# Weighted expert rows: rows stationary with features on the partitions, and the final weight multiplied before the factor

## What was changed

The v rows become stationary, cut into 8 chunks of 128 features, and `weighted` (32 columns) moves. All 32 picks add up in one bank, with the features on the partitions, where the gated add reads it: the two copies and the fold are left out. At the end the residual is multiplied by the final norm's weight after its squares are taken and before the factor is waited for, and by the factor last.

```diff
             for j in range(PICKS):
                 ...
                 pe.wait_ge(v_landed[j % V_SLOTS], 16 * (j // V_SLOTS + 1))
-                rows = slice(j % GROUPS * OWN, (j % GROUPS + 1) * OWN)
-                for half in range(2):
-                    ins = nc.tensor.matmul(acc_banks[half][rows, :], weighted[:, j, :], v_rows[:, j % V_SLOTS, 512 * half:512 * (half + 1)],
-                                           start=(j < GROUPS), stop=(j >= PICKS - GROUPS))
+                for c in range(DC):
+                    ins = nc.tensor.matmul(bank[1][:, c * OWN:(c + 1) * OWN], cut_cols(v_rows[:, j % V_SLOTS, :], c), weighted[:, j, :],
+                                           start=(j + c == 0), stop=(j == PICKS - 1 and c == DC - 1))
                 ins.then_inc(s["v_used"], 1)
-            pe.wait_ge(s["acc_set"], 2)
-            fold(bank[3], acc_sb, range(DC)).then_inc(s["folded"], 1)
             sum_own(OWN)
...
             log_exp_tables()
-            act.wait_ge(s["v_used"], PICKS)
-            nc.scalar.activation(acc_sb[:, 0:512], acc_banks[0][:, :], ACT.Copy).then_inc(s["acc_set"], 1)
             factors(own_features)
...
             dve.wait_ge(s["v_used"], PICKS)
-            nc.vector.tensor_copy(acc_sb[:, 512:1024], acc_banks[1][:, :]).then_inc(s["acc_set"], 1)
-            dve.wait_ge(s["folded"], 1)
-            add_gated(bank[3], gate_f)
+            add_gated(bank[1], gate_f)
             dve.wait_ge(s["own_resid_set"], 2)
             own_squares(own_resid, 1)
+            step(nc.vector.tensor_tensor(own_resid[:, :, :], own_resid[:, :, :], over_tokens(vcols("final"), DC), ALU.mult))
             dve.wait_ge(s["rstd_set"], 10)
-            step(nc.vector.tensor_tensor(result[:, :, :], own_resid[:, :, :], over_chunks(rstd[:, 0:OWN], DC), ALU.mult))
             settle()
-            nc.vector.tensor_tensor(result[:, :, :], result[:, :, :], over_tokens(vcols("final"), DC), ALU.mult).then_inc(s["result_set"], 1)
+            nc.vector.tensor_tensor(result[:, :, :], own_resid[:, :, :], over_chunks(rstd[:, 0:OWN], DC), ALU.mult).then_inc(s["result_set"], 1)
```

More of the change, by code:

```diff
@@ L377, in build @@
         pick_w = put("pick_w", [P, PICKS])
-        acc_sb = put("acc_sb", [P, D])
         own_add = put("own_add", [P, DC, OWN])
@@ L482, in build @@
         query_banks = [bank[6], bank[1]]
-        acc_banks = [bank[1], bank[2]]
         block = ctx.enter_context(nc.Block())
```

## The program it belongs to

```python
def block(xb):                                   # peer(): xb is (128 tokens, 1024)
    ...
    idx = jnp.take_along_axis(cand_i, pos, axis=-1)          # (tokens, 8 heads, 16)
    g = jax.nn.softmax(best_s, axis=-1)
    u = expert_u[idx]
    act = jax.nn.gelu(jnp.einsum('cd,chkd->chk', xb, u).astype(jnp.float32), approximate=False)
    w = (g * act).astype(xb.dtype)
    return jnp.einsum('chk,chkd->cd', w, expert_v[idx])
...
    x = x + g_f[:, None, :] * peer(h, ...)
return rmsnorm(x, final_norm)
```

## Where the time went without the edit

| | us |
|---|---|
| median of 3 runs (lowest, highest) | 571.07 (570.48, 571.55) |
| profiled execution, its own time | 564.76 |
| span of its slowest core, core 0 (all cores) | 563.0 (555.8 to 563.0) |
| PE busy, 3318 matmul records | 469.9 |
| DVE busy | 358.9 |
| POOL busy | 110.3 |
| v-row matmuls (L1285), 128 records: busy / idle before them | 47.0 / 60.3 |

### One profiled run, no edit

The page is one execution under the profiler, slowest core; times in us unless marked ns, Lnnn a source line. Parts: engine busy times, 40 slices in busy tenths (PEclk is TensorE's granted clock), DMA queues, the critical chain, the costliest instruction groups (busy, mean ns, idle before and its releaser), DMA issues.

```text
span 563.0 us, 8342 instructions; the slowest of 8 cores (555.8 to 563.0 us)
## 1 busy us (share of the span) xinstructions
PE 469.9 (83%) x3318; PEld 372.1 (66%) x3318; DVE 358.9 (64%) x739; ACT 210.6 (37%) x392; POOL 110.3 (20%) x143
## 2 busy tenths in 40 slices
PE   5799998999989999999999999799988502835355
PEld 1479986669969999999999999594544301211112
DVE  0669768767498697877797665894413969324342
ACT  1833336976535444444454444422312201100010
POOL 2400100000000111111111000400000587776500
PEclk9599999999989999999999999989769755976768
DMA  8979974008508999899889887699314599999970
GB/s 204 314 185 300 287 231 153 1 2 265 211 1 228 322 302 305 290 315 300 294 302 291 261 266 245 196 309 299 116 53 171 177 294 323 336 321 336 309 282 19
DMA packets 37030, 132.51 MB, mean 235 GB/s; under 512 B 4392, under 2 KB 4776, under 8 KB 36832
## 3 DMA queue, kind: packets, MB, share of 16 engines
q0 software_dynamic: 18848, 69.58, 38.2%
q1 hardware_dynamic: 18000, 62.35, 34.5%
q10 hardware_dynamic: 144, 0.06, 0.1%
HBM read 131.81 MB, written 0.16 MB: 234 GB/s over the span
## 4 chain that ended last, share of the span: by engine, by line
PE 66%; DMA 11%; DVE 9%; POOL 6%; issue 5%; ACT 2%; another core or an unknown queue 0%; DVEq 0%; POOLq 0%; ACTq 0%
PE psum L938 11%; PE psum L940 10%; PE psum L939 10%; DMA u_rows<-up_experts,expert 4%; POOL u_rows L547 4%; PE psum L1092 4%; PE psum L1093 4%; PE psum L1094 4%; PE psum L1285 3%; DMA v_rows<-down_experts,expert 3%; PE psum L1039 2%; PE psum L1122 2%; POOL v_rows L547 2%; DMA consts<-const 2%; PE psum L1025 2%
## 5 line engine op out<-in xcount | busy, mean ns | idle before, releaser
L938 PE MATMUL psum<-x_high,w_high 128*128 128x256 f32 (+1 forms) x536 | 153.2, 286 | 3.4 <-DVE x_low L1366 3.4
L940 PE MATMUL psum<-x_high,ring_low 128*128 128x256 f32 (+1 forms) x536 | 152.4, 284 | 0.0
L939 PE MATMUL psum<-x_low,w_high 128*128 128x256 f32 (+1 forms) x536 | 152.4, 284 | 0.0
L1318 DVE TENSOR_TENSOR ring_low<-ring,w_high 128x1024 fp32r<-128x1024 f32 x96 | 117.2, 1221 | 31.8 <-ACT w_high L618 31.8
L618 ACT ACTIVATE w_high<-ring 128x1024 fp32r<-128x1024 f32 x96 | 101.1, 1055 | 61.2 <-PE psum L940 41.3
L938 PEld LDWEIGHTS psum<-x_high,w_high 128*128 128x128 f32 x536 | 102.4, 191 | 7.3 <-issue 6.6
L940 PEld LDWEIGHTS psum<-x_high,ring_low 128*128 128x128 f32 x536 | 102.5, 191 | 0.0
L939 PEld LDWEIGHTS psum<-x_low,w_high 128*128 128x128 f32 x536 | 102.0, 190 | 0.1
L1285 PE MATMUL psum<-v_rows,weighted 128*32 128x512 f32 x128 | 47.0, 812 | 60.3 <-DMA v_rows<-down_experts,expert 29.5
L1285 PEld LDWEIGHTS psum<-v_rows,weighted 128*32 128x32 f32 x128 | 11.9, 137 | 95.0 <-issue 82.8
L531 POOL DMA_DIRECT2D ada_slots<-w_ada x46 | 24.4, 530 | 253.0 <-DVE modv L1349 253.0
(11 more groups left out here) (278 smaller groups left out, 633.9 us busy)
## 6 DMA issues: line engine op xcount, KB each, us to landing
ring<-weights SPq DMA_DIRECT2D x110, 512.0 KB, 6.1
ada_slots<-w_ada POOLq DMA_DIRECT2D x48, 512.0 KB, 6.6
late<-weights POOLq DMA_DIRECT2D x12, 512.0 KB, 13.2
ring<-weights_q SPq DMA_DIRECT2D x8, 384.0 KB, 5.2
bias<-bias_line POOLq DMA_DIRECT2D x3, 512.0 KB, 8.7
small_sb<-small POOLq DMA_DIRECT2D x1, 1536.0 KB, 12.6
resid<-x_t SPq DMA_DIRECT2D x4, 272.0 KB, 10.5
consts<-const POOLq DMA_DIRECT2D x1, 860.0 KB, 6.7
```

The source lines that it names most:

```text
L938: nc.tensor.matmul(b[:, 0:n], cut_cols(high, c), xh, start=(c == 0), stop=False)
L939: nc.tensor.matmul(b[:, 0:n], cut_cols(high, c), xl, start=False, stop=False)
L940: ins = nc.tensor.matmul(b[:, 0:n], cut_cols(low, c), xh, start=False, stop=(c == DC - 1))
L1318: nc.vector.tensor_tensor(ring_low[:, u % RING, :], ring[:, u % RING, :], w_high[:, u % HIGHS, :].bitcast(F32), ALU.subtract).then_inc(s[" ...
```

## Timing with the edit

Slower: a run takes 4.6% more time than it did.

| | before | after |
|---|---|---|
| median, us (lowest to highest, 4 runs each) | 570.78 (569.35 to 571.55) | 595.12 (593.74 to 597.12) |
| ratio of the times, 95% interval | | 1.0455 [1.0424, 1.0486] |
| profiled execution, its own time, us | 564.76 | 594.72 |
| span of its slowest core, us | 563.0 (core 0) | 592.9 (core 2; core 0: 592.8) |
| busy time of the v-row matmuls, us (records) | 47.0 (128) | 109.4 (512) |

A forecast was written before the change was run, and what follows sets the result against it. The prediction took TensorE's v-row passes at half clock to bound the kernel: 36.7 - 2.7 - 0.45 = +33.5 us, so 571.1 becomes 604.6, stated as 603 us, range 577 to 613.

The forecast's parts named there:

- Sixteen passes a pick: V-row sums: each pick's 8 matmuls are two passes each, 512 in all, at 0.113 us a pass, 1.8 us a pick, full clock.
- the doubling: V-row sums at granted clock 0.50: the price of a pick doubles from 1.8 to 3.6 us.
- Such a stream is never granted the full clock: V-row stage: moving 32 columns, then waiting for the next load, works the array too little for clock 1.00.
- One of the rows given as a reason for the half clock: 402 to 406 us, before the v stage: TensorE busy all 4 us with 256-column tiles, yet at 0.50.
- TensorE is late from the first group of picks: V-row stage: 32 picks of 3.62 us from 474.8 end at 590.6 us against 553.9, 36.7 us later.
- 2.7 us saved by the copy and the fold: Behind the last pick: copy and fold, 553.88 to 556.63 us, are gone, saving 2.7 us.
- 0.45 by the multiplication: Kernel's end: one 0.42 us multiplication moves under the factor's wait, counted as 0.45 us saved.
- A difference of spans added to the median: Whole kernel: +33.5 us, worked out from profile times, added to 571.1 us to give 604.6.
- The case of full clock: Last eight picks: with 1.00 granted after some 3 us, 14.5 + 1.5 us against 9.1; kernel about 575 us.
- The way to not slower: Last eight picks: full clock, 0.082 us a pass, 10.5 us; kernel 569.3 us; faster 0.04, within 0.2% 0.02.

## Review

### Why the prediction was right

The main cause of the measured 24.3 us (570.8 to 595.1 us) is TensorE's time for the v rows: 512 passes, each with a 128x128 load and only 32 moving columns, run at half clock (0.50) throughout, 109.4 us in one piece where 47.0 us with idle time between them had been enough. The forecast was 603 us, in a range of 577 to 613; the direction held, and so did the half clock and the unbroken stream; the size was 7.9 us too large.

- *Sixteen passes a pick, priced by the fold at the end of the kernel before, which has the same form: 0.113 us at full clock, twice that at half.* The count is exact (512 records). The price at full clock was right: with the clock granted by filler matmuls ahead of the stage, the stream's first passes took 0.111 us each. What was mis-sized is the doubling, which was the author's assumption. At half clock a pass measured 0.2133 us and not 0.226, so the stage was forecast at 115.8 us and took 109.4, 6.4 us less.

- *Such a stream is never granted the full clock.* It held: the granted clock was 0.50 in every window of the slowest core's stage although TensorE was recorded busy all the time. With 128 columns moved by each load in place of 32 (four copies of them, into two banks in place of one), the clock rose to 1.00 in the long groups (550 to 560 us), a pass took 0.112 us, and the kernel was at 1.0059 [1.0006, 1.0112] of the time before; the changed kernel was at 1.0455. Nearly nine tenths of the loss thus go with the half clock. With the full clock granted by filler matmuls ahead of the stage, the same stream of 32 columns kept it for about 4 us and then ran at 0.50 for good. Recorded busy time does not tell the clock: 109 us of matmuls without a gap ran at 0.50. That the reason is an array worked less was the author's estimate; the runs show the clock with each number of moving columns, not why.

- *One of the rows given as a reason for the half clock does not bear on it.* The forecast pointed at matmuls with 256 moving columns that ran at half clock from 402 to 406 us with TensorE busy. In the same trace core 1 ran the same matmuls at the full clock, 0.64 us for eight records in place of 1.08. First core 0's row, then core 1's, then core 1's window with its clock:

```profile
402.20 1.08 PE L1167 MATMUL psum<-v_kv,q_abs 128*32 128x256 f32 x8
...
399.26 0.64 PE L1167 MATMUL psum<-v_kv,q_abs 128*32 128x256 f32 x8
...
399.20:401.60 2.40, 2.40 (x36) 0.69 (x36) 0.58 (x2) 0.90 (x4) 0.00 (x0) 1.00 0.00 0
```

That the stream would stay at 0.50 was a judgement, then, that no row had shown; the changed kernel's trace and the runs with wider moving columns and with filler matmuls bore it out only afterwards.

- *TensorE is late from the first group of picks, and the whole stage lies on the path.* It held: no gap in 109.4 us, and VectorE waited the last 36.2 us for it. The forecast let the stage start at 474.8 us, as in the kernel before; on the slowest core it started at 477.6, when the first v row had landed. So it was forecast to end at 590.6 and ended at 587.0: the later start took back 2.9 of the 6.4 us, which was luck. With half of the feature chunks left out (256 passes, still at half clock) the kernel took 569.4 us beside 569.2 before: passes that fit between the arrivals of rows cost nothing, only the last group counts.

- *2.7 us saved by the copy and the fold, 0.45 by the multiplication.* Both held. From the last pass to the store's issue it was 560.85 - 553.88 = 6.97 us before and 3.76 after, 3.2 us less. The multiplication alone, put into the kernel before, shortened its part of the chain from 4.18 to 3.73 us; its time (0.9981, interval [0.9942, 1.0021]) cannot tell 0.4 us from nothing.

- *A difference of spans added to the median.* By spans the forecast was +33.5 us, and the profiles show 563.0 to 592.9, +29.9: the 6.4 us of the price less the 2.9 of the later start. Between the medians it is +24.3. The profiled execution before had taken 564.8 us, 6.0 below its median, the one after 594.7, 0.4 below. So 5.6 us of the miss lie between the spans of two profiled executions and the medians: the one before was unusually quick, and the quickest of 25 later ones of the same kernel took 565.7. What made it quick was not looked into. The forecast also went from 604.6 us, its sum, to 603 without a stated reason, which happened to be 1.6 us nearer.

- *The other side.* The case of full clock was put at about 575 us, +4. With the wide moving operand the full clock was granted, in the last eight picks after the first 3 us (0.50 from 546 to 549 us, 0.99 from there), and the kernel took 0.6% more than the one before [0.06%, 1.1%], with 16.05 us for the last eight picks, where 16.0 had been worked out. The way to not slower asked for 0.082 us a pass, the pace of 96-column loads; with 128-column loads a pass took 0.112.

### What to carry to other kernels

Count the loads that each choice of the stationary operand brings: here it was 512 of 128x128 in place of 128 of 128x32, at 595.1 us against 570.8. The columns that moved behind a 128x128 load did not set the length of a pass: 32 and 128 of them took 0.213 and 0.211 us at half clock. Price a stream of short matmuls at the clock that a trace shows for a stream of the same shapes and length, not by the share of time in which TensorE is recorded busy; one stretch at half clock on one core says little, as another core may run the same matmuls at the full one (1.08 and 0.64 us for the same eight records here). A step removed behind a group (3.2 us here) is worth taking only if the group in front does not grow by more, and its growth counts on the path from the moment at which the engine no longer waits for data.

### What the runs showed of the hardware

- A busy TensorE at half clock: 109.4 us of unbroken 32-column passes behind 128x128 loads at 0.50 on the slowest core. With 128 columns moving behind each load the granted clock rose to 1.00 (550 to 560 us), in a kernel that also wrote to two banks in place of one.
- Moving 128 columns in place of 32 behind a 128x128 load took no longer at either clock: 0.112 and 0.211 us a pass, against 0.111 and 0.213.
- Half the clock did not quite double a pass: 0.111 to 0.112 us at 1.00, 0.2133 at 0.50.
- More useless work made the kernel faster: four copies of each moving column took the changed kernel from 4.55% above the one before to 0.59% above it.
- A granted clock is lost in the middle of unbroken work: with filler matmuls ahead of the v rows it was 1.00 for about 4 us of the 32-column stream (477.2 to 481 us) and 0.50 from there, with TensorE recorded busy throughout.
